# Expert stages of a one-core decoder step: the eight gather chunks of a batch in one stand, and the scatter of a pair as one block in five banks

## The chip, the cores and the metric

One core of one Trainium2 chip runs the whole step as one program. The metric is the device time of one execution in microseconds (us). Engines are named as the profile names them: PE is TensorE (PEld its weight loads), DVE is VectorE, ACT is ScalarE, SP is SyncE, which issues the weight transfers.

## What is computed

One step of a decoder with two layers, for 256 prompt tokens and 64 sample tokens together (320 rows of 1024 floats). Layer 0 mixes by pooling, layer 1 by sparse attention, and both end with the same mixture of 16 experts, of which each token takes two. The change lies in the mixture:

```python
def hmoe(xn, r_group, r_expert, w_gu, w_down):
    ...
    comb = jnp.sum(jax.nn.one_hot(eid, N_EXPERTS, dtype=jnp.float32) * wts[..., None], axis=1)
    y = jnp.zeros((n, D), jnp.float32)
    for e in range(N_EXPERTS):
        gu = x2 @ w_gu[e]
        hdn = jax.nn.silu(gu[:, :D_EXPERT]) * gu[:, D_EXPERT:]
        y = y + comb[:, e:e + 1] * (hdn @ w_down[e]).astype(jnp.float32)
    return y.astype(xn.dtype).reshape(B, T, D)
```

`comb` is zero but for a token's two experts, so the kernel computes an expert only for the rows that chose it, up to 64 of them.

## The kernel before

`moe` (L830) is the expert stage of one layer; it is called for layer 0 and layer 1. Its instructions are written out by hand, one queue an engine, with semaphores between them. The 16 experts go in eight pairs p = 0 to 7, and in two batches of eight experts. On PE, in order:

- `gather(b, c)` (L958): the rows of all eight experts of batch b, 512 slots, for chunk c of the 1024 features: five fp32r matmuls of 128x128 by 512 (a 0/1 matrix `SG` picks the rows; the rows are given as a high and a low part) into one of the banks 5, 6, 7 in turn. ACT copies each chunk to `XS` (`copy_gathered`, L1114) and counts `xs`.
- `gate_up(e)` (L975): for k = 0 to 7, two matmuls of 128x64 by 512 that stand side by side in the array (64 slots as stationary columns), into bank e % 2. A matmul of plain fp32 leaves two records in the trace, so one k has four. For the first expert of a batch, chunks 0 and 1 are gathered first and chunk k + 2 behind each k. For the second expert of a pair, four of the six scatters of the pair before stand behind k = 0 and k = 4.
- `turn_hidden(e)` (L999): two transposes of the hidden rows into bank 2, which ACT copies to `HT` (`copy_hidden`, L1125).
- `turn_scatter(p)` (L1006): three matmuls that turn the pair's `SG` and bring the routing weights along, into bank 6; ACT copies the turned matrix to `ST`, DVE sums the weights of each slot (`slot_weights`).
- `down(p)` (L1019): for m = 0 and 1, sixteen records each, into banks 3 and 4; it waits for both copies of `HT`. Then ACT and DVE form the weighted result as a high and a low part in `YP` (`down_high`, `down_low`).
- `scatter(p, m)` (L1038): six of them, for three token tiles by two halves, each two fp32r matmuls of 128x128 by 512 (128x64 for the third tile of 64 tokens). They take `ST` and `YP` of the pair and put the result in a bank; DVE adds it to the residual `H` (`add_sums`, L1206) and counts `added`. Before the change they use banks 5 and 7 by turns.

So for a pair p the order on PE is gate_up(2p), gate_up(2p+1) with scatters 0 to 3 of pair p-1 inside, turn_hidden(2p), scatters 4 and 5, turn_hidden(2p+1), turn_scatter(p), down(p). The scatters of the last pair stand at the end.

Weights come through a ring of 17 slots of 1024 KB. A pair takes 12 units, eight for gate and up, four for down. `used` counts the units that PE is through with, after every second k of gate_up and in down; SP waits for it and then issues the next unit into the freed slot (L930, L510). At the start of a stage 17 units have been asked for in advance. Behind the last unit of layer 0 SP issues the first weights of the attention stage (L936).

Of the kernel before, what the change touches and what calls it, by code (L numbers as in the profile page):

```python
# [20 lines left out]
P = 128  # L21
D = 1024
KD = D // P
SEQ, NSEQ, STEPS = 256, 8, 8
NEWTOK = NSEQ * STEPS
TOK = SEQ + NEWTOK
TILE_ROWS = (P, P, NEWTOK)
NT = len(TILE_ROWS)
# [434 lines left out]
PAIRS = NE // 2  # L463
# [313 lines left out]
def router_weights(nc, dve, M, R, exp_in, exp_out, ready, listed, chain):  # L777
# [18 lines left out]
    st.add(V.tensor_tensor(T["hot2"], T["hot2"], four(T["diff"]), ALU.mult))  # L796
    st.add(V.tensor_tensor(comb[:, :, :].rearrange("p i (g e) -> p i g e", g=NG), T["hot1"], T["hot2"], ALU.add))
    st.add(V.tensor_copy(parts[:, :, :, 0], comb[:, :, :]))
    V.tensor_tensor(parts[:, :, :, 1], comb[:, :, :], parts[:, :, :, 0].bitcast(F32), ALU.subtract).then_inc(ready, 1)
# [30 lines left out]
def moe(nc, I, O, M, R, layer):  # L830
# [10 lines left out]
    with ExitStack() as ctx:  # L841
# [62 lines left out]
        def scatter_bank(p, m):  # L904

            return ps[((5, 7, 5, 7, 5, 7), (5, 7, 0, 1, 5, 7))[p == PAIRS - 1][m]]

# [49 lines left out]
        def _(pe):  # L957
# [16 lines left out]

            def gate_up(e, following=None):  # L975
                b, x = e // BATCH, e % BATCH
                reach(pe, hid, e - 1)
                if x == 0:
                    for c in range(2):
                        gather(b, c)  # L980
                for k in range(KD):
# [9 lines left out]
                    if k % 2:  # L991
                        last.then_inc(used, 1)
                    if following is not None and k % 4 == 0:
                        for m in range(2):
                            scatter(following, k // 2 + m)
                    if x == 0 and k + 2 < KD:
                        gather(b, k + 2)

# [7 lines left out]
            def turn_scatter(p):  # L1006
# [7 lines left out]
                for i, rows in enumerate(TILE_ROWS):  # L1014
                    last = pe.matmul(ps[6][:, i * TURNED:i * TURNED + 2 * NE + rows], SG[0:rows, i, cols],  # L1015
                                     R["parts"][0:rows, i, 0:2 * NE + rows], start=True, stop=True)
                last.then_inc(sturned, 1)

            def down(p):  # L1019
                pe.wait_ge(ht, 2 * p + 2)  # L1020
                reach(pe, yl, 2 * p)
                for m in range(NF // 2):
                    n = UNITS * p + KD + 2 * m
# [14 lines left out]
            def scatter(p, m):  # L1038
# [4 lines left out]
                if m == 0:  # L1043
                    pe.wait_ge(yl, 2 * p + (2 if p < PAIRS - 1 else 1))
                    pe.wait_ge(st_ready, p + 1)
                    pe.wait_ge(xs, gathered_by(min(p + 1, PAIRS - 1)))
                    reach(pe, added, NM * p)
                    if p == PAIRS - 1:
                        pe.wait_ge(hid, NE)
                if p < PAIRS - 1 and m >= 2:  # L1050
                    pe.wait_ge(added, NM * p + m - 1)
                if p == PAIRS - 1 and m >= 4:
                    pe.wait_ge(added, NM * p + m - 3)
                for part in range(2):
# [7 lines left out]
            for p in range(PAIRS):  # L1062
                gate_up(2 * p)
                gate_up(2 * p + 1, p - 1 if p else None)
                turn_hidden(2 * p)
                if p:
                    scatter(p - 1, 4)
                    scatter(p - 1, 5)
                turn_hidden(2 * p + 1)
                turn_scatter(p)  # L1070
                down(p)
# [29 lines left out]
            if layer == 0:  # L1101
                keep_streaming(nc, M, 2, 3)

# [65 lines left out]
        def _(dve):  # L1169
# [44 lines left out]
            for p in range(PAIRS):  # L1214
                hidden_of(2 * p)
                if p:
                    add_sums(p - 1, 0, 4)
                hidden_of(2 * p + 1)
                if p:
                    add_sums(p - 1, 4, NM)  # L1220
                slot_weights(p)
# [1554 lines left out]
```

## Time and profile before

| | us |
|---|---|
| Three runs, median | 961.85 |
| Three runs, lowest and highest | 961.15, 961.92 |
| Profiled execution: span from the first to the last instruction | 949.6 |
| What lies between that span and the median | 12.25 |
| PE busy in the span | 892.1 |
| Expert stage of layer 0, from the first gather to the last add | 85.7 to 314.9 |
| Expert stage of layer 1, from the first gather to the last add | 711.4 to 944.7 |

The page has no time of its own for the profiled execution beside its span; the time of a run is taken as the span and the 12.25 us around it. In the rows below a time is in us from the start of the span. A row of the timeline gives start, length, engine, line, operation, what it writes and reads, the tile shape, and in how many records (x4); in square brackets the idle time of the engine before it and what ended it. Lengths of PE records overlap, because matmuls are pipelined: from start to start is what counts. A row of the chain of waits gives the start and the length of a piece, and these pieces follow each other.

### The profile page before, as it was taken

The page shows a single profiled execution, that of the slowest core. Times are in us where ns is not written, and L with a number is a line of the kernel's source. Part 1 is how long each engine was busy: PE and PEld are TensorE (multiplying, and loading weights), DVE is VectorE, ACT ScalarE, POOL GpSimd, SP SyncE. Part 2 cuts the span into 40 slices and gives each one's busy share as a digit, 9 for nine tenths or more (in the row PEclk, how much of TensorE's full clock was granted, in tenths as well). Part 3 has the DMA queues.
Part 4 walks back from the last instruction along what each step waited for, and adds up shares of the span by engine and source line. Part 5 has one row for each costly group of instructions (what it writes and reads, how often), then busy time and mean ns, then how long its engine had stood idle before and what let it go on. Part 6 is the DMA issues. An engine that isn't in the chain of part 4 may idle for free. (4 is left out here: it accounts for less than half of the span.)

```text
span 949.6 us, 14367 instructions
## 1 busy us (share of the span) xinstructions
PE 892.1 (94%) x5366; PEld 463.9 (49%) x5367; DVE 345.9 (36%) x1030; ACT 275.5 (29%) x611; POOL 31.9 (3%) x112
## 2 busy tenths in 40 slices
PE   4999999999999999989999996799979999999997
PEld 4877333343333444459766664455453333433332
DVE  2344022212222505345355555777254122312223
ACT  2132211121111211251476764566143111111111
POOL 0000000000000000023011110000000000000000
PEclk9999999999999999999999999899999999999999
DMA  9997999999999814465867745580076999999992
GB/s 307 382 372 287 379 420 421 420 419 419 419 419 424 331 38 204 170 238 163 303 240 244 257 164 194 203 335 2 1 276 227 390 420 420 420 419 420 418 418 90
DMA packets 66920, 287.07 MB, mean 302 GB/s; under 512 B 10448, under 2 KB 18000, under 8 KB 41239
## 3 DMA queue, kind: packets, MB, share of 16 engines
q1 hardware_dynamic: 64623, 279.41, 74.7%
q10 hardware_dynamic: 2224, 6.69, 1.8%
q8 instruction: 46, 0.75, 0.3%
q14 instruction: 27, 0.22, 0.1%
HBM read 279.06 MB, written 15.50 MB: 310 GB/s over the span
## 5 line engine op out<-in xcount | busy, mean ns | idle before, releaser
L989 PE MATMUL bank<-arena 128*64 128x512 f32 x1024 | 235.0, 600 | 0.0
L989 PEld LDWEIGHTS bank<-arena 128*64 128x64 f32 x1024 | 68.4, 137 | 135.3 <-issue 132.7
L1029 PE MATMUL bank<-arena,moe_hiddenT 128*64 128x512 f32 x512 | 113.4, 595 | 0.5
L1206 DVE TENSOR_TENSOR residual<-bank,residual 128x512 f32<-128x512 f32 (+1 forms) x96 | 61.3, 682 | 57.5 <-PE bank L1055 57.5
L1183 DVE TENSOR_TENSOR moe_hidden<-moe_silu,bank 128x256 f32<-128x256 f32 x32 | 13.5, 422 | 184.1 <-ACT moe_silu L1119 184.1
L1119 ACT ACTIVATE moe_silu<-bank 128x256 f32<-128x256 f32 x32 | 12.3, 383 | 215.5 <-PE bank L989 215.5
L1029 PEld LDWEIGHTS bank<-arena,moe_hiddenT 128*64 128x64 f32 x512 | 35.4, 137 | 66.5 <-issue 63.9
L302 PE MATMUL bank<-arena 128*128 128x256 f32 x192 | 45.2, 394 | 14.2 <-DMA arena<-in_pages_raw 12.5
L1197 DVE SCALAR_TENSOR_TENSOR moe_down_parts<-bank,moe_slot_weight,moe_down_parts 128x512 fp32r<-128x512 f32 x32 | 24.0, 751 | 94.6 <-ACT moe_down_parts L1141 94.6
L1055 PE MATMUL bank<-moe_down_parts,moe_scatter 128*128 128x512 f32 (+1 forms) x192 | 57.4, 421 | 0.2
L1141 ACT ACTIVATE moe_down_parts<-bank,moe_slot_weight 128x512 fp32r<-128x512 f32 x32 | 22.0, 687 | 95.8 <-PE bank L1029 95.8
L971 PE MATMUL bank<-moe_gather,ffn_x_parts 128*128 128x512 f32 x160 | 46.1, 420 | 3.7 <-DVE ffn_x_parts L748 2.2
L302 PEld LDWEIGHTS bank<-arena 128*128 128x128 f32 x192 | 37.3, 197 | 20.5 <-DMA arena<-in_pages_raw 12.1
L1909 PE MATMUL bank<-upper_b,arena 128*128 128x256 f32 x192 | 45.4, 385 | 0.0
L1055 PEld LDWEIGHTS bank<-moe_down_parts,moe_scatter 128*128 128x128 f32 (+1 forms) x192 | 29.6, 171 | 32.5 <-issue 22.7
L971 PEld LDWEIGHTS bank<-moe_gather,ffn_x_parts 128*128 128x128 f32 x160 | 28.1, 190 | 31.9 <-ACT arena L1114 17.8
L1451 PE MATMUL bank<-arena,upper_b 128*128 128x512 f32 x96 | 42.0, 595 | 0.1
L1909 PEld LDWEIGHTS bank<-upper_b,arena 128*128 128x128 f32 x192 | 35.1, 190 | 5.0 <-issue 0.4
L1114 ACT ACTIVATE arena<-bank,gainsT 128x512 f32<-128x512 f32 x32 | 22.0, 687 | 46.6 <-PE bank L971 46.6
L1909 PE MATMUL bank<-arena 128*128 128x256 f32 x128 | 32.8, 389 | 0.0
L1698 ACT ACTIVATE arena<-arena 128x256 f32<-128x256 f32 (+1 forms) x64 | 28.3, 444 | 12.3 <-DVE arena L1688 9.3
L1451 PE MATMUL bank<-arena 128*128 128x512 f32 (+1 forms) x96 | 31.2, 485 | 0.0
(331 smaller groups left out, 1050.1 us busy)
## 6 DMA issues: line engine op xcount, KB each, us to landing
arena<-in_gate_up_units SPq DMA_DIRECT2D x128, 1024.0 KB, 18.2
arena<-in_down_units SPq DMA_DIRECT2D x64, 1024.0 KB, 19.4
arena<-in_pages_raw SPq DMA_DIRECT2D x32, 256.0 KB, 4.4
arena<-in_pages_sel SPq DMA_DIRECT2D x32, 256.0 KB, 5.4
upper_b<-in_pages_sel SPq DMA_DIRECT2D x32, 256.0 KB, 5.6
out_new_win_sample<-in_state_win SPq DMA_DIRECT2D x1, 8064.0 KB
arena<-in_kv_columns SPq DMA_DIRECT2D x3, 2048.0 KB, 25.2
upper_b<-in_pages_raw SPq DMA_DIRECT2D x24, 256.0 KB, 4.1
```

The lines of the kernel that those rows point to most:

```text
L302: last = pe.matmul(at, self.W1[:, kind, half, i, :], rhs, start=(half + i == 0), stop=(half + i == 8), skip_group_check=True)
L971: last = pe.matmul(ps[5 + n % 3][:, 0:BATCH * CAP], XP[:, part, i, c * P:(c + 1) * P], SG[:, i, :], start=(part + i == 0), stop=(i == 2))
L989: last = pe.matmul(ps[e % 2][g * CAP:(g + 1) * CAP, :], XS[:, k, x * CAP:(x + 1) * CAP], w[:, :, g, :], start=(k == 0), stop=(k == KD - 1))
L1029: last = pe.matmul(ps[3 + half][x * CAP:(x + 1) * CAP, :], HT[:, x, c, m * CAP:(m + 1) * CAP], RW[:, place_of(layer, n + x), c, half * 512 ...
L1055: last = pe.matmul(scatter_bank(p, m)[0:rows, :], ST[:, t * P:t * P + rows], YP[:, half, part, :], start=(part == 0), stop=(part == 1))
L1114: A.activation(XS[:, c, :], ps[5 + n % 3][:, 0:BATCH * CAP], ACT.Copy, scale=gT[:, gi, c:c + 1]).then_inc(xs, 1)
L1141: A.activation(YP[:, half, 0, :], ps[3 + half][:, :], ACT.Copy, scale=WS[:, p % 2:p % 2 + 1])\
L1197: V.scalar_tensor_tensor(YP[:, half, 1, :], ps[3 + half][:, :], WS[:, p % 2:p % 2 + 1], YP[:, half, 0, :].bitcast(F32), ALU.mult, ALU.subt ...
L1206: V.tensor_tensor(hv, scatter_bank(p, m)[0:rows, :], hv, ALU.add).then_inc(added, 1)
L1451: last = pe.matmul(bank[:, 0:w], T[:, k, i * P:(i + 1) * P], W[:, k, at:at + w], start=(k == 0), stop=(k == KD - 1))
L1698: act.activation(pp, pp, ACT.Exp, bias=self.sm[:, s, y:y + 1], scale=SCALE, accum_out=self.sm[:, s, 4 + y:5 + y]).then_inc(self.expd, 1)
L1909: last = pe.matmul(at, W1[:, kind, half, i, :], rhs, start=(half + i == 0), stop=(half + i == 8), skip_group_check=True)
```

## The change

In `gate_up`, all eight chunks of a batch are gathered ahead of the first k, and neither gathers nor scatters stand between the k any more. Scatters 0 to 4 of pair p-1 stand behind gate_up(2p+1) as one block, and scatter 5 between turn_scatter(p), which moves ahead of it, and turn_hidden(2p+1). They use banks 3, 4, 5, 7, 0 and again 5; in the last pair they use six different banks. The waits follow from that: scatter 4 waits for the hidden rows that were read from bank 0, scatter 5 for the third add (bank 5), `down` for two adds (banks 3 and 4), `gate_up` of an even expert for the fifth add (bank 0). On DVE the six adds stand together behind both hidden_of. `turn_scatter` takes all 128 rows of the third tile, and for this a memset clears the unused half of the routing weights. At the end of layer 0 the filler matmuls use bank 3.

```diff
@@ router_weights
     st.add(V.tensor_tensor(comb[:, :, :].rearrange("p i (g e) -> p i g e", g=NG), T["hot1"], T["hot2"], ALU.add))
+    st.add(V.memset(comb[NEWTOK:P, NT - 1, :], 0.0))
     st.add(V.tensor_copy(parts[:, :, :, 0], comb[:, :, :]))
...
-            return ps[((5, 7, 5, 7, 5, 7), (5, 7, 0, 1, 5, 7))[p == PAIRS - 1][m]]
+            return ps[((3, 4, 5, 7, 0, 5), (5, 7, 0, 1, 2, 6))[p == PAIRS - 1][m]]
...
-            def gate_up(e, following=None):
+            def gate_up(e):
                 b, x = e // BATCH, e % BATCH
                 reach(pe, hid, e - 1)
+                if e % 2 == 0 and e >= 4:
+                    pe.wait_ge(added, NM * (e // 2 - 2) + 5)
                 if x == 0:
-                    for c in range(2):
+                    for c in range(KD):
                         gather(b, c)
...
-                    if following is not None and k % 4 == 0:
-                        for m in range(2):
-                            scatter(following, k // 2 + m)
-                    if x == 0 and k + 2 < KD:
-                        gather(b, k + 2)
...
-                    last = pe.matmul(ps[6][:, i * TURNED:i * TURNED + 2 * NE + rows], SG[0:rows, i, cols],
-                                     R["parts"][0:rows, i, 0:2 * NE + rows], start=True, stop=True)
+                    last = pe.matmul(ps[6][:, i * TURNED:i * TURNED + 2 * NE + rows], SG[:, i, cols],
+                                     R["parts"][:, i, 0:2 * NE + rows], start=True, stop=True)
...
             def down(p):
                 pe.wait_ge(ht, 2 * p + 2)
                 reach(pe, yl, 2 * p)
+                if p:
+                    pe.wait_ge(added, NM * (p - 1) + 2)
...
             def scatter(p, m):
...
-                    if p == PAIRS - 1:
-                        pe.wait_ge(hid, NE)
-                if p < PAIRS - 1 and m >= 2:
-                    pe.wait_ge(added, NM * p + m - 1)
-                if p == PAIRS - 1 and m >= 4:
-                    pe.wait_ge(added, NM * p + m - 3)
+                if p == PAIRS - 1 and m == 2:
+                    pe.wait_ge(hid, NE)
+                if p == PAIRS - 1 and m == NM - 1:
+                    pe.wait_ge(ws, 2 * p + 2)
+                if p < PAIRS - 1 and m == 4:
+                    pe.wait_ge(hid, 2 * p + 3)
+                if p < PAIRS - 1 and m == 5:
+                    pe.wait_ge(added, NM * p + 3)
...
             for p in range(PAIRS):
                 gate_up(2 * p)
-                gate_up(2 * p + 1, p - 1 if p else None)
+                gate_up(2 * p + 1)
+                if p:
+                    for m in range(NM - 1):
+                        scatter(p - 1, m)
                 turn_hidden(2 * p)
+                turn_scatter(p)
                 if p:
-                    scatter(p - 1, 4)
-                    scatter(p - 1, 5)
+                    scatter(p - 1, NM - 1)
                 turn_hidden(2 * p + 1)
-                turn_scatter(p)
                 down(p)
...
-                keep_streaming(nc, M, 2, 3)
+                keep_streaming(nc, M, 3, 3)
...
                 hidden_of(2 * p)
-                if p:
-                    add_sums(p - 1, 0, 4)
                 hidden_of(2 * p + 1)
                 if p:
-                    add_sums(p - 1, 4, NM)
+                    add_sums(p - 1, 0, NM)
```

## Rows read from the trace of the kernel before

**Rows 1.** The page: engine totals, and GB/s in 40 slices of 23.7 us.

```profile
PE 892.1 (94%) x5366; PEld 463.9 (49%) x5367; DVE 345.9 (36%) x1030; ACT 275.5 (29%) x611; POOL 31.9 (3%) x112
...
GB/s 307 382 372 287 379 420 421 420 419 419 419 419 424 331 38 204 170 238 163 303 240 244 257 164 194 203 335 2 1 276 227 390 420 420 420 419 420 418 418 90
```

**Rows 2.** The page's costliest groups: busy us, mean ns | idle before, releaser.

```profile
L989 PE MATMUL bank<-arena 128*64 128x512 f32 x1024 | 235.0, 600 | 0.0
...
L1114 ACT ACTIVATE arena<-bank,gainsT 128x512 f32<-128x512 f32 x32 | 22.0, 687 | 46.6 <-PE bank L971 46.6
```

**Rows 3.** The chain of waits in layer 1: start us, length us, what.

```profile
768.57 7.09 PE bank L1029 x32
...
826.38 2.53 PE bank L971 x10
828.91 1.01 PE bank L989 x4
829.92 1.36 PE bank L971 x5
...
932.53 7.14 PE bank L1029 x32
```

**Rows 4.** Timeline around scatters inside gate_up of layer 1: PE, and weight loads.

```profile
782.79 0.60 PE L989 MATMUL bank<-arena 128*64 128x512 f32 x2
...
784.92 0.14 PEld L989 LDWEIGHTS bank<-arena 128*64 128x64 f32 x2 [0.28 <-issue]
785.35 0.14 PEld L989 LDWEIGHTS bank<-arena 128*64 128x64 f32 x2 [0.28 <-issue]
```

**Rows 5.** Timeline of the turns before one down of layer 1: PE, ACT, weight loads.

```profile
792.09 1.18 PE L1055 MATMUL bank<-moe_down_parts,moe_scatter 128*64 128x512 f32 x4
...
793.10 0.38 PE L1003 MATMUL bank<-constants,moe_hidden 128*128 128x128 f32 x2
...
793.24 0.67 PE L1015 MATMUL bank<-n_weight_parts_and_ident,moe_gather 128*128 128x160 f32 x3
793.52 0.37 ACT L1125 COPY moe_hiddenT<-bank 128x256 f32<-128x256 f32 x1 [0.78 <-PE bank L1003]
793.94 0.19 PEld L1029 LDWEIGHTS bank<-arena,moe_hiddenT 128*64 128x64 f32 x3 [0.16 <-ACT moe_hiddenT L1125]
```

**Rows 6.** Timeline of the same turns: end of gate_up, first turn, DVE's adds.

```profile
791.36 0.60 PE L989 MATMUL bank<-arena 128*64 128x512 f32 x2
...
791.89 0.44 PE L1003 MATMUL bank<-constants,moe_hidden 128*128 128x128 f32 x2
...
792.84 1.28 DVE L1206 TENSOR_TENSOR residual<-bank,residual 64x512 f32<-64x512 f32 x2
```

**Rows 7.** Timeline of SP's issues (L510), and the last down unit's use.

```profile
274.31 2.14 SPq L510 DMA_DIRECT2D arena<-in_down_units  x1
...
305.94 0.14 PEld L1029 LDWEIGHTS bank<-arena,moe_hiddenT 128*64 128x64 f32 x2 [0.28 <-issue]
...
721.79 9.82 SPq L510 DMA_DIRECT2D arena<-in_gate_up_units  x3
...
903.49 1.55 SPq L510 DMA_DIRECT2D arena<-in_down_units  x1
```

**Rows 8.** DMA issues around 721.8, 826.5, 274.3 and 903.5: KB, us to landing.

```profile
arena<-in_gate_up_units SPq DMA_DIRECT2D x1, 1024.0 KB, 4.7
...
arena<-in_gate_up_units SPq DMA_DIRECT2D x2, 1024.0 KB, 24.4
...
arena<-in_down_units SPq DMA_DIRECT2D x1, 1024.0 KB, 27.0
...
arena<-in_down_units SPq DMA_DIRECT2D x1, 1024.0 KB, 26.8
```

**Rows 9.** Stretches: us, busy (records) of each engine, PEclk, DMA share, GB/s.

```profile
712.00:716.00 4.00, 1.80 (x7) 1.06 (x7) 3.64 (x7) 0.39 (x3) 0.00 (x0) 1.00 1.02 428
716.00:720.00 4.00, 4.00 (x11) 1.56 (x10) 3.38 (x20) 1.19 (x2) 0.00 (x0) 0.57 0.32 131
768.00:794.00 26.00, 25.93 (x122) 9.76 (x121) 7.14 (x14) 3.77 (x10) 0.00 (x0) 1.00 1.01 420
```

## The prediction

> **What bounds the kernel now.** I read the engine totals first: TensorE (PE) is busy 892.1 of 949.6 us, and the two expert stages (85.7 to 314.9 us and 711.4 to 944.7 us) run with the DMA engines at 420 GB/s as well [rows 1]. Next the costliest groups: the gate-and-up products of L989, the largest of them, show 0.0 us of PE idle time before them in all [rows 2]. So inside an expert stage PE is never starved, and what an edit is worth there is PE start-to-start time: how far apart two instructions begin, not how long one is shown as busy. The DMA side is the second bound and has to be carried along: one expert unit of 1024 KB at 420 GB/s takes 2.50 us, a pair of experts uses 12 units, hence 30.0 us of DMA for 25.4 us of PE (the down products of two following pairs begin at 768.57 [rows 3] and 793.94 [rows 5]). DMA lives from the 17 ring slots that are full at the start, and its lead shrinks by 4.6 us a pair. The reader should see two clocks: PE's, which the change shortens, and the landing of the last unit, which it can't move.
>
> **Part 1: eight gather chunks in one stand.** Today a chunk (five fp32r matmuls, 128x128 tiles) alternates with one k of the first gate-and-up product (four records, 128x64 tiles). In the chain of waits, whose pieces run from start to start, ten gathers in a row take 2.53 us, the four records of one k 1.01 us and five gathers between two products 1.36 us [rows 3]: one round is 2.37 us, and five more gathers in a row cost 2.53 - 1.36 = 1.17 us, 0.234 each. Four gate-and-up records cost 0.86 us (two every 0.43 us, 784.92 to 785.35 [rows 4]). 2.37 - 1.17 - 0.86 = 0.34 us is the price of leaving one form and coming back. The change takes away six of these round trips a batch (seven entries become one), and there are two batches in each of two layers: 6 x 0.34 = 2.04 us a batch, **4.1 us a layer**. What could take the place of the switch is ACT's copy of each chunk (L1114, 687 ns [rows 2]): three banks turn round, a chunk takes 5 x 0.234 = 1.17 us, so the copy of chunk c-3 is done more than 1 us before chunk c asks for its bank. Chunk 7's copy ends about 1 us into the gate-and-up product and is used 6 us in. Cost: nothing.
>
> **Part 2: the scatter as one block.** Today four of the six scatters stand inside gate_up(2p+1), in two places. From the last two records before a place (782.79) to the second pair of records after it (784.92) is 2.13 us [rows 4]; less 0.86 for those four records and 4 x 0.234 = 0.94 for the scatters leaves 0.33 us; the other place of the pair is alike. Gone with the change: **0.66 us a pair**. In return two things appear. First, turn_scatter moves ahead of the last turn_hidden. Today turn (793.10), copy on ACT (793.52, 0.37 us) and down (793.94) are a fixed chain of 0.84 us, and turn_scatter (793.24) runs under it: of its 0.70 us up to 793.94, 0.16 us is waiting for the copy, 0.54 us is work [rows 5]. After the change the chain of 0.84 us stands bare and the work of turn_scatter stands before it. I take 0.50 us, a little under 0.54 because the third of its matmuls now has 128 rows like the two before it. Secondly the two scatters of tile 2 (128x64) are split: four of them take 792.09 to 793.10 = 1.01 us for 0.94 us at their own pace [rows 5], so one more entry is 0.07 us. Net 0.66 - 0.50 - 0.07 = **+0.1 us a pair**, seven pairs a layer: 0.7 us. Pair 0 has no scatter: zero.
>
> The page "TensorEngine Tiling (Array Packing)" of the Trainium skill, section Key Properties, says that every change of tiling mode drains the engine, which would charge the split twice (in and out of 128x64) at half a round trip each, 0.33 us instead of 0.07. The row shows 0.07 for both ways together and decides. By the page a pair would lose 0.17 us, and the time would be 14 x 0.27 = 3.8 us above my forecast.
>
> New waits on PE: scatter 5 waits for the DVE's third add (bank 5 again). DVE is free when hidden_of(2p+1) is through; today that is 792.84, 1.48 us after the last gate-and-up record (791.36), and an add takes 0.64 us at most (two in 1.28 us) [rows 6]. The third ends 1.48 + 3 x 0.64 = 3.40 us after that record; PE reaches scatter 5 after 0.53 (the step from 791.36 to the next form at 791.89) + 0.10 + 10 x 0.234 + 0.07 + 0.14 (turn, 793.10 to 793.24) + 0.50 = 3.68 us. It holds by 0.2 to 0.3 us; if it doesn't, turn_hidden(2p+1) and down(p) are queued behind it, and each 0.1 us costs 1.4 us in 14 pairs. The waits of down(p) (second add) and of the next gate_up (fifth add) come over 1 us and over 5 us after those adds. **Bounds** for a pair: 0.66 - 0.54 - 0.33 = -0.2 us (the split priced as a whole round trip) to 0.66 - 3 x 0.14 = +0.25 us (turn_scatter at the step of the turn before it, the split free).
>
> **Part 3: edits at nothing.** One memset more in the router's DVE chain, which even at the 0.64 us of a 128x512 add lies 13.7 us (two gate-and-up products, 64 records) ahead of the first turn_scatter. More banks in the last pair: behind the last down the chain of waits runs over DVE's adds, back to back, so scatters that no longer wait for adds change nothing. keep_streaming's other bank: nothing.
>
> **Part 4: the DMA queue behind it.** SP issues a unit when gate_up or down has used its slot. With all gathers first, the first issue of layer 1 moves from 721.79 [rows 7] by 25 more gathers (5.9 us), less a round trip, to 727.3 us, and from there one comes every 1.7 us (two k) instead of every 4.7 (two rounds; three issues in 9.82 us [rows 7]). Alone in the queue a unit lands 4.7 us after issue [rows 8]. Today the third issue begins at 731.3 and the fourth a round and a k later, 734.5, which lands at 739.2. After the change the fourth lands at 727.3 + 4.7 + 3 x 2.5 = 739.5. From there the queue stays full either way, with issues that come up to 2 us earlier: no loss, up to 1 us gained. In layer 0 the queue is already full from earlier loads, and at the second gather units take 24.4 us to land [rows 8], so the queue outlasts the 11 us in which nothing will be released there. So landings stay where they are, and PE runs towards them. Layer 0: the last down unit is issued at 274.31 [rows 7] and lands 27.0 us later [rows 8], 301.3; PE uses it at 305.94 today [rows 7]. PE would come 4.1 + 0.7 = 4.8 us earlier, at 301.1, so it waits: the saving of layer 0 is cut to **4.5 us**. Layer 1: 903.49 + 26.8 = 930.3 [rows 7, 8] against use 3.5 us (eight steps of 0.43) after down's first record at 932.53 [rows 3], 936.0: 5.7 us of room, **4.8 us** fit. The next stage's weights follow in the same queue; they are not late today, and PE shows no wait for a unit.
>
> **Sum.** 4.5 + 4.8 = 9.3 us off the span of 949.6 us, 940.3 us; the 12.25 us between it and the median of 961.85 us (the three runs differ by 0.8 us) lie outside the span and stay: **952.5 us**.
>
> **Rivals.**
> (a) The pairs lose instead of gain: 14 x -0.2 gives 8.2 - 2.8 = 5.4 us saved, 956.5 us, and with scatter 5 waiting 0.1 us too 957.9 us (DMA then cuts nothing). For it: a margin of 0.2 us, and the bare chain of 0.84 us. Against: the gaps are read from the same pair.
> (b) The refill binds: if the later first issue moved the last landing of layer 1 by the full 5.5 us, 930.3 + 5.5 = 935.8 us would leave 0.2 us of layer 1's gain: 957.1 us. Against: today's queue isn't full at the start of that layer (131 GB/s over 716 to 720 us [rows 9]).
> (c) More: pairs at +0.25 us give a layer 5.9 us, cut to 5.7 in layer 1, while layer 0 stays at 4.5: 951.7 us; with landings up to 1 us earlier 950.5 us. DMA forbids more.
> (d) It doesn't do what it says: in layer 1 the granted clock is 0.57 over 716 to 720 us, for the most part its lower level of 1.2 GHz instead of 2.4, after PE was busy 1.80 of 4.00 us [rows 9]. If the stand of 40 gathers doesn't bring it back, its 9.4 us may double; 1.7 us of that is paid today (0.43 x 4.00), so up to 7.7 us more: 960.2 us, no change. Against: PE is at work all the time (4.00 of 4.00 us) in either order.
> (e) Slower: the bare wait before down, about 0.5 us of PE idle in each pair, lets the clock fall. One fall costs 1.7 us by the same row; in 14 pairs 23.8 us, 976 us; it decides from six falls (10.2 us against 9.3). Against: today's pair has 0.16 us idle and a granted clock of 1.00 over 768 to 794 us [rows 9], and the fall at 716 us came after 4 us with PE idle for more than half. The page "TensorE: Matmul & The Clock Gate", Part 1 ("A second HAM failure mode: psum-queue depth-cycling"), says that short idles between groups of matmuls can make the clock swing; no expert pair of this trace shows it.
>
> **How the numbers follow.** Forecast case, 951.5 to 954.5 us: 0.56. (a) 0.22, (b) 0.05, (c) 0.06, (d) 0.06, (e) 0.05. Two tenths left out: (d), (e) and the far end of (a) and (c); range 950.5 to 957.8 us. A measurement of this kernel tells 0.2% (1.9 us) from no change: faster 0.56 + 0.22 + 0.05 + 0.06 = 0.89, same 0.06, slower 0.05.
>
> **What would show it.** Right: L971 as one stretch of 40 records in about 9.4 us; L1055 as x10 behind gate_up(2p+1); about 0.5 us of PE idle before L1029, put down to ACT L1125; a pair at 25.3 us; PE waiting for a down unit once, in the last pair of layer 0, for some 0.3 us. Wrong: PE idle before L1055 put down to DVE L1206 (a), a DMA wait in layer 1's last pair (b), a granted clock under 1.00 in a pair (e) or past 720 us (d).

## The result and the profile after

The changed kernel took **943.66 us** (median of four runs, 942.40 to 946.07), the kernel before 961.5 us beside it (the three runs that were shown and one more, 952.97): ratio 0.987, 95% interval 0.9821 to 0.992. On a second occasion with more runs (below) it was 949.45 against 955.37 us, ratio 0.9932, interval 0.9899 to 0.9965. I had forecast 952.5 us and a range of 950.5 to 957.8; the direction was right, the time lies below the range. Medians stand over all runs; ratios and intervals leave out runs more than 1.5% above the fastest of their kernel. Single runs of one kernel differ by more than my whole forecast gain, and the granted clock with them; the experiments take that apart. In the changed kernel's code line 972 is the gather, 992 gate-and-up, 1001 and 1013 the turns, 1029 down, 1057 the scatter, 1210 the adds.

The page of the changed kernel: engine totals, and GB/s in 40 slices of 23.6 us, as [rows 1].

```profile
PE 876.5 (93%) x5366; PEld 473.9 (50%) x5367; DVE 342.4 (36%) x1032; ACT 274.5 (29%) x611; POOL 31.9 (3%) x112
...
GB/s 287 355 391 258 379 419 420 420 419 420 418 419 426 402 60 172 190 172 224 299 276 228 268 146 225 146 396 2 1 206 214 414 419 419 421 419 420 418 419 178
```

The same work (5366 matmul records) takes PE 15.6 us less, and the DMA engines still run at 420 GB/s in both expert stages. The costliest groups, as [rows 2] (busy us, mean ns | idle before, releaser):

```profile
L992 PE MATMUL bank<-arena 128*64 128x512 f32 x1024 | 223.3, 593 | 1.5 <-DMA arena<-in_gate_up_units 1.5
...
L1029 PE MATMUL bank<-arena,moe_hiddenT 128*64 128x512 f32 x512 | 113.6, 595 | 7.7 <-ACT moe_hiddenT L1129 7.4 <-DMA arena<-in_down_units 0.3
...
L1057 PE MATMUL bank<-moe_down_parts,moe_scatter 128*128 128x512 f32 (+1 forms) x192 | 51.7, 404 | 0.0
```

The line of the down products in the kernel before:

```profile
L1029 PE MATMUL bank<-arena,moe_hiddenT 128*64 128x512 f32 x512 | 113.4, 595 | 0.5
```

Three things are to be seen. The down products, with 0.5 us of idle time before them until now, show 7.4 us of waiting for ACT's copy, 0.46 us in each of 16 pairs. The scatters wait for nothing (0.0), so the new wait on the third add costs nothing. And where [rows 2] had 0.0 us before the gate-and-up products, 1.5 us are now put down to DMA.

The chain of waits in layer 1 (start us, length us, what; a piece begins where the one before ends), as [rows 3], in two stretches:

```profile
764.82 7.09 PE bank L1029 x32
771.91 13.73 PE bank L992 x64
785.64 2.50 PE bank L1057 x10
...
813.12 0.22 PE bank L1001 x2
813.34 0.27 PE bank L1013 x3
813.61 0.49 PE bank L1057 x2
814.10 0.23 PE bank L1001 x2
...
814.36 0.38 ACT moe_hiddenT L1129
...
814.78 7.09 PE bank L1029 x32
821.87 9.53 PE bank L972 x40
```

The forty gathers stand together in 9.53 us, two gate-and-up products run without a break in 13.73 us, ten scatters follow in 2.50 us, and from one down product (764.82) to the second after it (814.78) are 49.96 us: 24.98 us a pair, where it was 25.37 us [rows 3, 5].

The last pair of layer 0 in the timeline (start, length, line; in brackets PE's idle time before and what ended it):

```profile
273.57 7.09 PE L1029 MATMUL bank<-arena,moe_hiddenT 128*64 128x512 f32 x32 [0.46 <-ACT moe_hiddenT L1129]
...
289.61 1.94 PE L992 MATMUL bank<-arena 128*64 128x512 f32 x8 [0.36 <-DMA arena<-in_gate_up_units]
292.10 1.94 PE L992 MATMUL bank<-arena 128*64 128x512 f32 x8 [0.55 <-DMA arena<-in_gate_up_units]
294.59 1.94 PE L992 MATMUL bank<-arena 128*64 128x512 f32 x8 [0.56 <-DMA arena<-in_gate_up_units]
...
300.69 3.65 PE L1029 MATMUL bank<-arena,moe_hiddenT 128*64 128x512 f32 x16 [0.46 <-ACT moe_hiddenT L1129]
304.65 3.65 PE L1029 MATMUL bank<-arena,moe_hiddenT 128*64 128x512 f32 x16 [0.31 <-DMA arena<-in_down_units]
```

Here PE has caught up with the landings: four waits, the three at gate-and-up products 2.49 us apart (289.61, 292.10, 294.59), which is the 2.50 us that a unit takes at 420 GB/s. This one step takes 27.12 us (273.57 to 300.69) instead of 24.98.

### The profile page after: what moved, and what is told of

It reads as the page before. It is cut to its first block and busy times, and to the rows that moved or that the text cites. A ratio compares the mean times of both kernels' runs of the same rounds, so it can differ in the third digit from the quotient of the medians.

```text
span 942.6 us, 14369 instructions
## 1 busy us (share of the span) xinstructions
PE 876.5 (93%) x5366; PEld 473.9 (50%) x5367; DVE 342.4 (36%) x1032; ACT 274.5 (29%) x611; POOL 31.9 (3%) x112
## 5 line engine op out<-in xcount | busy, mean ns | idle before, releaser
L992 PE MATMUL bank<-arena 128*64 128x512 f32 x1024 | 223.3, 593 | 1.5 <-DMA arena<-in_gate_up_units 1.5
L992 PEld LDWEIGHTS bank<-arena 128*64 128x64 f32 x1024 | 73.1, 137 | 147.6 <-issue 143.5
L302 PE MATMUL bank<-arena 128*128 128x256 f32 x192 | 47.9, 412 | 14.2 <-DMA arena<-in_pages_raw 12.4
L1210 DVE TENSOR_TENSOR residual<-bank,residual 128x512 f32<-128x512 f32 (+1 forms) x96 | 58.6, 679 | 0.2 <-PE bank L1057 0.2
L1057 PE MATMUL bank<-moe_down_parts,moe_scatter 128*128 128x512 f32 (+1 forms) x192 | 51.7, 404 | 0.0
L302 PEld LDWEIGHTS bank<-arena 128*128 128x128 f32 x192 | 39.2, 207 | 21.3 <-DMA arena<-in_pages_raw 12.1
L972 PE MATMUL bank<-moe_gather,ffn_x_parts 128*128 128x512 f32 x160 | 40.6, 411 | 3.7 <-DVE ffn_x_parts L748 2.2
L972 PEld LDWEIGHTS bank<-moe_gather,ffn_x_parts 128*128 128x128 f32 x160 | 30.8, 195 | 14.2 <-issue 3.4
L1911 PE MATMUL bank<-arena 128*128 128x256 f32 x128 | 32.8, 389 | 0.0
L1525 ACT ACTIVATE arena<-bank,row_stats 128x256 f32<-128x256 f32 (+3 forms) x21 | 11.2, 560 | 64.1 <-PE bank L1453 50.2
```

The lines of the kernel that those rows point to most:

```text
L302: last = pe.matmul(at, self.W1[:, kind, half, i, :], rhs, start=(half + i == 0), stop=(half + i == 8), skip_group_check=True)
L972: last = pe.matmul(ps[5 + n % 3][:, 0:BATCH * CAP], XP[:, part, i, c * P:(c + 1) * P], SG[:, i, :], start=(part + i == 0), stop=(i == 2))
L992: last = pe.matmul(ps[e % 2][g * CAP:(g + 1) * CAP, :], XS[:, k, x * CAP:(x + 1) * CAP], w[:, :, g, :], start=(k == 0), stop=(k == KD - 1))
L1057: last = pe.matmul(scatter_bank(p, m)[0:rows, :], ST[:, t * P:t * P + rows], YP[:, half, part, :], start=(part == 0), stop=(part == 1))
L1210: V.tensor_tensor(hv, scatter_bank(p, m)[0:rows, :], hv, ALU.add).then_inc(added, 1)
L1911: last = pe.matmul(at, W1[:, kind, half, i, :], rhs, start=(half + i == 0), stop=(half + i == 8), skip_group_check=True)
```

## The experiments

The table gives, from the trace of one execution of each, the stage from the start of the first gather to the start of the last scatter in layer 0 and in layer 1, and the usual step from one down product to the next. These repeat: the kernel before gives 227.19 and 227.18 us in layer 0 in two profiles, the first part alone 223.07 and 223.05. Layer 1 has some 1.1 us more wherever the low clock at its start lasts longer (marked +: the first down product then begins 30.8 to 31 us after the first gather instead of 29.7; in the second profile of before 32.95 instead of 31.79). The runs come from several occasions on more than one chip, each with runs of the kernel before beside them, so a median is to be set against the runs of before that the text names with it. The 64 runs of before are all those whose span is on record; the first four (961.92, 961.85, 961.15 and 952.97 us) are not among them.

| kernel | layer 0 | layer 1 | pair | runs | median us |
|---|---|---|---|---|---|
| before | 227.19 | 231.32 | 25.37 | 64 | 955.69 |
| before_again (second profile) | 227.18 | 232.46 + | 25.37 | 1 | 954.37 |
| the change (after) | 222.46 | 224.20 | 24.98 | 4 | 943.66 |
| after_again | 222.66 | 225.39 + | 25.00 | 12 | 949.45 |
| gather_alone | 223.07 | 227.18 | 25.37 | 12 | 953.46 |
| gather_again | 223.05 | 227.13 | 25.37 | 6 | 946.46 |
| scatter_alone | 224.00 | 228.39 | 24.98 | 12 | 949.96 |
| cover | 222.66 | 225.60 + | 24.68 | 12 | 947.34 |
| light (less loaded) | 219.78 | 224.19 | 24.98 | 1 | 945.98 |
| cover_light (less loaded) | 217.76 | 222.15 | 24.68 | 1 | 935.94 |
| store_first | 220.60 | 224.20 | 24.98 | 12 | 943.95 |
| cover_store | 221.16 | 225.37 + | 24.68 | 6 | 948.97 |
| after_fill | 222.56 | 224.37 | 25.00 | 6 | 941.72 |
| store_first_fill | 220.82 | 224.23 | 24.98 | 6 | 939.79 |

The start of the last scatter is not the end of the stage: DVE's six adds of the last pair end it. Where the second part of the change is in, the last scatters no longer wait for adds and begin earlier against them, so this measure shows up to 0.5 us that the stage doesn't gain. The adds of layer 0, in the kernel before and in the change:

```profile
311.24 3.67 DVE L1206 TENSOR_TENSOR residual<-bank,residual 128x512 f32<-128x512 f32 x6 [0.16 <-PE bank L1055]
```

```profile
309.99 3.67 DVE L1210 TENSOR_TENSOR residual<-bank,residual 128x512 f32<-128x512 f32 x6 [0.16 <-PE bank L1057]
```

From the first gather (85.68 and 88.68 us) to the end of the last add the stage takes, in layer 0 and layer 1:

| kernel | layer 0 | layer 1 | less than before |
|---|---|---|---|
| before | 229.23 | 233.35 | |
| gather_alone | 225.11 | 229.23 | 4.12 and 4.12 |
| scatter_alone | 226.53 | 230.66 | 2.70 and 2.69 |
| the change | 224.98 | 226.47 | 4.25 and 6.88 |

### Where the 12 us around the span come from

after_again is the changed kernel unchanged, beside 35 runs of the kernel before.

> The changed kernel once more, beside runs of the kernel before on the same chip. Theory 1 (my forecast was right in the stages, and the 12 us that I put outside the span were the gap between two levels of the kernel before): the runs of this chip give the kernel before near its profile, span 949.6 us plus about 1.9 us, and the difference is 7 to 11 us. Rival (the change itself takes away something of the 12 us): the kernel before is again near 961 us with a span near 949 us, and this one near 943 us: 17 to 18 us. The granted clock and the span beside each time say which.

Measured: 949.45 against 955.37 us, ratio 0.9932 (0.9899 to 0.9965). The span beside each time settles the first question: in each of all 154 runs of this study with a span, of whatever kernel, the time is 1.77 to 1.95 us above its span. So the 12.25 us did not lie outside the span. By this the profiled execution of before (span 949.6 us) was a run of about 951.5 us, and the three runs of 961 us, whose spans are not on record, were others with a longer span. Theory 1 holds in that, but not in its number: 5.9 us between the medians, less than the 7 to 11 us; the clock of these runs was 0.981 against 0.983, worth 1.7 us by the slope below.

before_again is the kernel before unchanged.

> The kernel before once more, to have a second profile of it. Its stages should take 227.2 and 231.3 us again, a pair 25.37 us, and what the span has more or less than 949.6 us should lie ahead of the stages, between them (about 398 us, more where the clock is lower) or behind them. If 12 us lie outside the span, the time is 12 us above it; by the runs so far 1.9 us.

Measured: 954.37 us at a span of 952.5, so 1.9 us outside. Three stretches of its trace, the stage of layer 0, the part between the layers and the stage of layer 1; the columns are stretch, length, PE busy (records), granted clock, DMA share, GB/s:

```profile
85.56:312.74 227.18, 226.21 (x999) 1.00 1.00 414
312.74:712.84 400.10, 373.10 (x3007) 0.96 0.54 197
712.84:945.30 232.46, 229.41 (x999) 0.99 0.89 363
```

The expert stage of layer 0 has the clock at 1.00 and takes what it took in the first profile. The differences lie between the layers (400.10 us at 0.96; in the first profile 398.5 us at 0.98) and at the start of layer 1. That stretch between the layers, of which the change touches only the first instructions, varies from 395.9 us (0.99) to 410.9 us (0.94, after_again) in these profiles. A line laid through all 154 runs, one level for each kernel and one common slope, gives 0.65 us of span for each 0.001 of mean granted clock, with 2.5 us of scatter left; the 64 runs of before have clocks from 0.970 (965.6 us) to 0.994 (948.9 us). At equal clock the change is worth 10.4 us by this line (0.7 us standard error). With a level for each kernel on each occasion it is 8.6 us (0.8) beside the 35 runs, and the kernel before itself then differs by 2 us between two occasions: the figures at equal clock are good to about 2 us.

### The first part alone

```diff
-                    for c in range(2):
+                    for c in range(KD):
                         gather(b, c)
...
-                    if x == 0 and k + 2 < KD:
-                        gather(b, k + 2)
```

> Only the first part of the change: all eight chunks of a batch ahead of the first gate-and-up product; the scatters stay inside gate_up as before. By the forecast (six round trips of 0.34 us a batch) 4.1 us a layer, 8.2 us in all, and no DMA wait in either layer (in layer 0 its last down unit lands 4.5 us ahead of today's use). By the rival that the longer stand pays for itself in later landings: layer 1 gains less than 1 us, so about 4 to 5 us in all.

Measured: ratio 0.9993 (0.9958 to 1.0027), so no gain in the ratio and 1.9 us in the median, although the stages are 4.12 and 4.14 us shorter, as forecast, and PE waits for no unit. The chain of waits in its layer 1:

```profile
784.72 7.09 PE bank L1027 x32
...
810.09 7.09 PE bank L1027 x32
817.17 9.54 PE bank L971 x40
```

The pair stays at 25.37 us and the stand is 9.54 us long. In the twelve runs the mean clock was 0.977 against 0.983 of the kernel before beside them, which by the slope is worth some 4 us. So I ran it again:

> The kernel with the first part of the change alone, a second time, on another occasion. Its stages were 4.1 us shorter each, yet its median only 1.9 us below before, at a mean clock of 0.977 against 0.983. If the lower clock belongs to this order of work, it is again near 0.977 here and the median again near that of before; if it was chance, clock near 0.983 and a median some 7 to 8 us below before.

Measured: 946.46 us against 959.07 us of before (six and eleven runs), ratio 0.9866 (0.9799 to 0.9933), mean clock 0.985. The lower clock did not come back (on another chip), so nothing shows that it belongs to this order of work. Over both occasions the first part is worth 8.8 us at equal clock (0.7), and 8.26 us in the stages.

### The second part alone

The changed kernel with the gathers taken back to the old alternation (the diff above, reversed).

> Only the second part: scatters as one block with the turns and five banks; chunks and gate-and-up products alternate as before. By the forecast 0.1 us a pair, 1.4 us in all. By the pair read in the changed kernel's trace (period 24.98 us for 25.37) 0.39 us a pair, 14 pairs: 5.5 us in all. Here no transfer should be waited for in either layer, so the pair's gain stands uncut; PE idle before the down product put down to ACT's copy about 0.46 us, 16 times.

Measured: stages 3.19 and 2.93 us shorter to the last scatter, 2.70 and 2.69 us to the last add, about seven pairs of 0.39 us; ratio 0.9967 (0.9931 to 1.0002), 5.6 us at equal clock (0.8). Its chain:

```profile
766.63 7.09 PE bank L1031 x32
773.72 13.73 PE bank L992 x64
787.45 2.50 PE bank L1059 x10
791.61 7.09 PE bank L1031 x32
```

The pair is 24.98 us from the first on: 0.39 us, not the 0.1 us of my forecast, and no transfer is in it. To the last add the two parts together would be 6.82 us in layer 0 and 6.81 us in layer 1. The change gives 4.25 and 6.88 us. **Layer 1 keeps everything, layer 0 loses 2.6 us.**

### What the scatter block costs and brings

In `cover` the turn of the scatter matrices goes back behind the last turn_hidden, under ACT's copy:

```diff
                 if p:
-                    for m in range(NM - 1):
+                    for m in range(4):
                         scatter(p - 1, m)
                 turn_hidden(2 * p)
-                turn_scatter(p)
                 if p:
-                    scatter(p - 1, NM - 1)
+                    for m in range(4, NM):
+                        scatter(p - 1, m)
                 turn_hidden(2 * p + 1)
+                turn_scatter(p)
                 down(p)
```

(with a sixth bank for scatter 5, and the waits that go with it).

> The changed kernel with the turn of the scatter matrices back behind the last turn_hidden, where it runs under ACT's copy, and scatters 4 and 5 between the two turn_hidden; six banks instead of five. By PE's own time the bare wait of 0.46 us before the down product is filled with the turn of 0.35 us: 0.35 us a pair, 14 pairs, 4.9 us less than the changed kernel. By the DMA bound (last unit of layer 0 waited for already by 1.8 us in all, last unit of layer 1 landing 0.3 us ahead of its use) at most 0.3 us less, and the DMA waits of the last pair grow by 2.4 us a layer instead.

Measured: the chain of its layer 1 and the timeline of its last pair in layer 0:

```profile
766.05 7.09 PE bank L1029 x32
...
790.73 7.09 PE bank L1029 x32
```

```profile
270.81 7.09 PE L1029 MATMUL bank<-arena,moe_hiddenT 128*64 128x512 f32 x32 [0.19 <-ACT moe_hiddenT L1130]
...
293.78 1.94 PE L992 MATMUL bank<-arena 128*64 128x512 f32 x8 [0.55 <-DMA arena<-in_gate_up_units]
299.60 3.65 PE L1029 MATMUL bank<-arena,moe_hiddenT 128*64 128x512 f32 x16 [0.19 <-ACT moe_hiddenT L1130]
303.85 3.65 PE L1029 MATMUL bank<-arena,moe_hiddenT 128*64 128x512 f32 x16 [0.60 <-DMA arena<-in_down_units]
```

A pair is 24.68 us, 0.30 us less than in the change, because the wait before the down product shrinks from 0.46 to 0.19 us. That separates the terms: taking the scatters out of gate_up is worth 25.37 - 24.68 = 0.69 us, and the bare turn with the split costs 0.30 us. But the last step of layer 0 is now 28.79 us (270.81 to 299.60), and the stage ends where it did, 222.66 us. In layer 1 the last step is 26.18 us, with 1.6 us of DMA waits; less its 1.13 us of low clock at the start the stage is 224.5 us against 224.2. Fourteen pairs of 0.30 us have bought nothing: by then **both layers are bound by their last landings**. The ratio to before is 0.9903 (0.9865 to 0.994), 10.9 us at equal clock (0.8), the same as for the change.

### Is it the landings?

Two kernels load the units of the last pair to half only:

```diff
-    sp.dma_start(M["ring"][:, place_of(layer, n)].rearrange("p a n -> p (a n)"), src).then_inc(M["unit_in"][n % RING], 16)
+    dst = M["ring"][:, place_of(layer, n)].rearrange("p a n -> p (a n)")
+    if n >= UNITS * (PAIRS - 1):
+        dst, src = dst[:, 0:D], src[:, 0:D]
+    sp.dma_start(dst, src).then_inc(M["unit_in"][n % RING], 16)
```

> The changed kernel, with the twelve units of the last pair of each layer loaded to half only; the other half of their slots keeps older weights, so part of the expert weights is left out of the result (and the test for tokens beyond an expert's capacity is set so high that none counts). By the DMA theory layer 0 gets back what its last pair waits: its last down product begins 24.98 us after the one before instead of 27.11, and the stage from the first gather to the last scatter goes from 222.5 to 219.9 us (227.2 of before, less 4.1 and 3.2). By the rival that the waits come from late issues the last step stays above 26 us. Layer 1 stays at 224.2 us, since nothing is waited for there.

> The kernel with the turn of the scatter matrices under ACT's copy and six banks, with the same half loads in the last pair of each layer (part of the expert weights left out). By the DMA theory the last steps come down to the 24.68 us of the other pairs (28.79 in layer 0, 26.18 in layer 1 with full loads), layer 0 takes 217.8 us and layer 1 224.2 - 7 x 0.30 = 222.1 us plus what the low clock at its start costs. By the rival that something on PE eats the gain the last steps stay above 26 us.

Measured: 219.78 us for light in layer 0 and 224.19 in layer 1; 217.76 and 222.15 us for cover_light, each within 0.15 us of the DMA theory. The timeline of light's last pair in layer 0 has no DMA wait, and its step is 24.98 us:

```profile
270.36 7.09 PE L1032 MATMUL bank<-arena,moe_hiddenT 128*64 128x512 f32 x32 [0.46 <-ACT moe_hiddenT L1132]
277.28 13.90 PE L995 MATMUL bank<-arena 128*64 128x512 f32 x64
295.34 7.09 PE L1032 MATMUL bank<-arena,moe_hiddenT 128*64 128x512 f32 x32 [0.46 <-ACT moe_hiddenT L1132]
```

So the landings alone hold 2.7 us of the change's gain in layer 0, and all 2 us a layer of cover's. The landings themselves say the same: in before, in either part alone, in the change and in cover the last unit of layer 0 lands 215.7 to 216.1 us after the first gather, however fast PE is; in light and cover_light it lands at 201.3 us.

### A version that gives some of it back

At the start of layer 0 SP issues four units, then the store of the last hidden piece, and waits for that store before it loads the unit whose slot it frees. Timeline of SP in the changed kernel, then in store_first, where the store is issued first:

```profile
88.25 1.96 SPq L510 DMA_DIRECT2D arena<-in_gate_up_units  x4
90.26 0.44 SPq L314 DMA_DIRECT2D hidden_first<-arena  x1
101.27 0.33 SPq L510 DMA_DIRECT2D arena<-in_down_units  x1
```

```profile
87.95 0.33 SPq L314 DMA_DIRECT2D hidden_first<-arena  x1
88.32 2.07 SPq L510 DMA_DIRECT2D arena<-in_gate_up_units  x4
90.50 0.45 SPq L510 DMA_DIRECT2D arena<-in_down_units  x1
```

```diff
+                early_hidden.store(sp, M, 2, early_hidden.last.rearrange("p k n -> p (k n)"))
                 for n in range(early_hidden.FREE + 2, RING):
                     load_unit(sp, I, M, layer, n)
-                early_hidden.store(sp, M, 2, early_hidden.last.rearrange("p k n -> p (k n)"))
```

> The changed kernel with one more change: at the start of layer 0's expert stage the store of the last hidden piece (256 KB) stands ahead of four unit loads in the DMA queue instead of behind them; unit 11, whose slot it frees, and all later units queue behind its landing. Now the landing of unit 11 comes 5.45 us after the one before (100.53 and 105.98), so the queue is empty for 2.95 us. By the DMA theory the queue stays full, 2.95 less 0.6 us for the store itself: layer 0's stage goes from 222.5 to about 220.2 us, and layer 1 stays. By the rival that the store takes its 11 us whatever stands ahead of it, nothing changes.

Measured: the freed unit is issued 10.0 us earlier, counted from the first gather (87.91 to 90.50 instead of 88.68 to 101.27), layer 0 takes 220.60 us, 1.9 us less than the change, layer 1 the same 224.20. Median 943.95 us against 957.39, ratio 0.988 (0.9837 to 0.9924). The store took 2.1 us to land instead of 10.9; its issue (KB, us to landing) in the change and in store_first:

```profile
hidden_first<-arena SPq DMA_DIRECT2D x1, 256.0 KB, 10.9
```

```profile
hidden_first<-arena SPq DMA_DIRECT2D x1, 256.0 KB, 2.1
```

So what stood ahead of it had made it long. cover and store_first together:

> Both: the turn of the scatter matrices under ACT's copy, and the store ahead of the four loads. By the DMA theory layer 0 is bound by its landings in either case, so its stage ends where the last kernel's does, about 220.2 us; layer 1 gains at most the 0.3 us by which its last unit is early. By PE's time alone both stages would be 2.1 us shorter than without the move.

Measured: 221.16 and 225.37 us (low clock at the start of layer 1 again), the step of the last pair of layer 0 27.27 us where store_first has 25.25; ratio 0.9869 (0.9785 to 0.9952), 11.9 us at equal clock (1.1). Landings bind, though the stage ends 0.56 us later than store_first's, not with it; my 220.2 us was 0.4 us too low for store_first and 1.0 for this one, since the last unit lands 214.0 and 214.5 us after the first gather, where I had taken 2.3 us off the change's 215.8. Why the second is 0.5 us later is open.

### An edit that I had priced at nothing

The changed kernel no longer lets the scatters of the last pair wait for adds, so PE's filler products behind layer 0 (L219) run earlier too, and PE then stands idle until the next stage. Timeline of before, of the change, and of the change with twelve fillers instead of six:

```profile
313.87 1.56 PE L219 MATMUL bank<-constants 128*128 128x256 f32 x6 [0.60 <-issue]
316.86 0.85 PE L1428 MATMUL bank<-constants,residual 128*128 128x128 f32 x6 [1.43 <-PEq L207]
```

```profile
311.37 1.47 PE L219 MATMUL bank<-constants 128*128 128x256 f32 x6
315.34 0.96 PE L1430 MATMUL bank<-constants,residual 128*128 128x128 f32 x4 [2.50 <-PEq L207]
```

```profile
307.98 2.77 PE L219 MATMUL bank<-constants 128*128 128x256 f32 x12
312.17 1.06 PE L1430 MATMUL bank<-constants,residual 128*128 128x128 f32 x8 [1.42 <-PEq L207]
```

```diff
-                keep_streaming(nc, M, 3, 3)
+                keep_streaming(nc, M, 3, 6)
```

> The changed kernel with twelve instead of six filler products on PE behind the last scatter of layer 0. In the changed kernel the six fillers run right behind the scatters and end 2.6 us before the next stage's first product; in two of its two profiles the granted clock is then 0.57 over the next 4 us, 1.7 us lost. In the kernel before they begin 0.6 us later and end 1.4 us before that product, and the clock is 1.00. Theory (the uncovered gap lets the clock fall): with twelve fillers the gap is 1.3 to 1.5 us, the clock of those 4 us is 1.00, and the next stage begins no later. Rival (the fall comes from elsewhere): 0.57 there again. The median can show at most 1 to 2 us of it.

> The store ahead of the four loads and twelve fillers behind layer 0, together: layer 0's stage 220.6 us, layer 1's 224.2 us, no fall of the clock in the 8 us behind layer 0. At equal clock 11.5 + 1.9 us less than the kernel before, some 13 us; in medians less if the clock of the other stages is lower than in the runs of before.

Stretches of 4 us behind the gap, the change first, then after_fill (busy time and records of PE, PEld, DVE, ACT and POOL, granted clock, DMA share, GB/s):

```profile
315.14:319.14 4.00, 3.80 (x17) 3.66 (x18) 2.32 (x4) 3.45 (x6) 0.00 (x0) 0.57 0.95 385
```

```profile
311.75:315.75 4.00, 3.51 (x20) 2.58 (x21) 2.54 (x5) 3.45 (x6) 0.00 (x0) 1.00 0.93 375
```

Measured: in the change PE is idle for 2.50 us in one piece, and the clock then falls (0.57 over 4 us, near its lower level of 1.2 GHz). It fell so in four of the eight profiles with six fillers and this gap (both of the change, light and cover_store), in neither profile with twelve, and in none of the four of before and of the first part alone, where fillers split the gap into 0.6 or 0.7 and 1.4 us. With twelve fillers the gap is 1.42 us, and the next stage starts 4.42 us after the last scatter instead of 4.20, against the expectation that it starts no later. Two profiles without a fall, where half of eight had one, fit the theory and don't prove it. after_fill: 941.72 us against 959.07 (ratio 0.9852, 0.978 to 0.9923). store_first_fill: **939.79 us** against 959.07, ratio 0.9839 (0.9779 to 0.99); at equal clock 13.6 us below before (1.1), where the change is 10.4 (0.7). It has the lowest median of the versions that load all weights. But store_first without the fillers is 13.0 us (0.8) below before at equal clock, so a gain from the fillers is not shown.

## Why the prediction was wrong, and what of it held

**The step that failed: 12.25 us "lie outside the span and stay".** Outside the span lie 1.8 to 1.95 us in every run that has a span on record. I subtracted the span of one execution from the median of others and called the rest a constant; it was the spread of the kernel itself, which moves by 18 us between runs, for the most part as the clock does. That the three runs agreed within 0.8 us hid this; why they did is not known. With 1.9 us in its place the same sum gives 949.6 + 1.9 - 9.3 = 942.2 us, near the 943.66 us. That it comes so near is in part luck, since 949.6 us is again the span of a single run, one with a high clock (0.990). Set against the median of all 64 runs of before it gives 955.69 - 9.3 = 946.4 us, where the sixteen runs of the change have 947.2. The range was built on the same base, so it missed too; moved by the same 10.35 us it would be 940.2 to 947.5 us. Nor does a measurement of this kernel resolve 0.2%, as I had written: the intervals above reach 0.33 to 0.5% to either side. The saving that I had put at 9.3 us is 11.1 us in the two stages (4.25 and 6.88), and the two terms below make the difference.

**Part 1 held.** 0.34 us a round trip was forecast. The first down product of layer 0 begins 25.32 us behind the first gather with the first part alone, 27.41 before: 2.09 us a batch, 0.35 us for each of six. Four batches, 8.3 us; the stages measured 8.24.

**Part 2 was mis-sized: 0.39 us a pair, not 0.1**, and beyond the upper bound of 0.25 us. The gain (0.66) was right: 0.69 by cover. The cost was not. I charged 0.50 us for the bare turn and 0.07 us for the split; together they are 0.30 us. The turn takes 0.27 us in the chain (813.34) and 0.35 us from its first record to scatter 5. I had taken it from the time up to the down product [rows 5], which as I read it holds the passage to another form as well, and that passage exists once in either order; no run tests this by itself. The split is free as far as the chain shows: ten records of scatters take 2.50 us, 0.25 us each with the entry into them, and scatter 5 alone takes 0.49 us for two. In the block of ten the first record of a 128x64 tile begins 0.23 us after the last of a 128x128 tile, as far apart as the others. By the drain on each change of mode that the Trainium skill names ("TensorEngine Tiling (Array Packing)", Key Properties) a pair would have lost time; the chain shows no such cost between these two tiles of one type.

**The DMA wall in layer 0 was right in size, wrong in place.** I capped layer 0 at 4.5 us (by my own two times, 305.94 and 301.3, it should have read 4.6); it gained 4.25 and 4.06 us to the last add (two profiles). I expected one wait of 0.3 us at the last down unit; that wait is there (0.31 us), but three at gate-and-up units (1.5 us) stand ahead of it. The scatters that stood in two places of 1.27 us among the last products (2.13 less 0.86 us [rows 4]) now come behind them, so those units are used up to 2.5 us earlier against the down product, and I had carried only the last unit along. **Layer 1** gained 6.88 us against 4.8, wholly by the mis-sized pair (seven times 0.29 us are 2.0). Its last unit lands at 927.51 and is used at about 927.9 (924.39 + 3.5): of the 5.7 us of room 0.4 us is left, and that much only because the unit also lands earlier, 217.4 us behind the first gather for 218.9, a little more than I had allowed in (c).

**The rivals.** (a), pairs that lose, fell: 0.0 us of PE idle before the scatters, 24.98 us a pair. (b) fell: no DMA wait in layer 1. (d) fell: the start of layer 1 costs what it did, since the first down moves by 2.09 us in layer 0 and 2.08 us in layer 1. (e) fell where I placed it: the granted clock is 1.00 over 764 to 790 us in spite of 0.46 us of idle time in each pair. Its mechanism may have turned up elsewhere, in the 2.50 us behind layer 0 that I had put among the edits at nothing.

**Open:** what lets the clock fall between the layers in one execution and not in the next. It does so in the kernel before too. The last wait for the output stores likewise differs between two profiles of the same kernel (8.25 and 6.58 us behind the last scatter in layer 1), with no cause shown.

## What to carry to other kernels

A span belongs to its own execution: before a median is compared with it, find out what one run adds to its own span, and how far the runs of one kernel lie apart and at what clock. When PE's work is pulled together against a stream of transfers, follow each unit's landing against its new use, not the last one alone; once PE reaches the landings, further PE savings buy nothing until the stream is moved, and a store in front of which loads are queued can be the place to move it. Moving work out of a tail also moves the filler behind it, and leaves the engine idle in one longer piece.

## What was new of the hardware

- A run's time is its span and 1.77 to 1.95 us, in 154 runs of eleven kernels.
- One core alone varies by up to 18 us (948.05 to 966.30 us, kernel before), with mean granted clocks of 0.994 to 0.970; 0.65 us for each 0.001.
- Going from 128x128 to 128x64 tiles within one type costs nothing that the chain shows, whereas leaving the gathers for the gate-and-up products and coming back costs 0.35 us.
- One 256 KB store took 10.9 us behind four loads of 1024 KB and 2.1 us ahead of them.
